# The start of a one-core trunk kernel: token rows on the weight strips' queue, adaptive strips in the order 0, 2, 1, 3, first projections in two halves of the channels

**Profile.** The page is one execution under the profiler, slowest core; times in us unless marked ns, Lnnn a source line. Parts: engine busy times, 40 slices in busy tenths (PEclk is TensorE's granted clock), DMA queues, the critical chain, the costliest instruction groups (busy, mean ns, idle before and its releaser), DMA issues.

```text
span 1617.5 us, 25586 instructions
## 1 busy us (share of the span) xinstructions
PE 1522.1 (94%) x9970; PEld 1046.3 (65%) x9971; DVE 897.1 (55%) x1520; ACT 383.7 (24%) x692; POOL 312.1 (19%) x315
## 2 busy tenths in 40 slices
PE   5999999999999999999999999999999989999792
PEld 2567567567567788888755558888775665555451
DVE  2557848758758889762277766564262223333224
ACT  4442432432432410001133325101101201111012
POOL 0206516416417500000000000000000032222122
PEclk9999999999999999999999999999999979999996
DMA  9803401401411467221101002132546379999994
GB/s 341 328 22 72 129 15 40 130 24 29 130 40 39 157 238 256 79 100 58 53 1 52 18 35 104 53 123 105 190 175 243 103 251 394 393 396 327 396 340 169
DMA packets 110349, 248.61 MB, mean 154 GB/s; under 512 B 5665, under 2 KB 15142, under 8 KB 110274
## 3 DMA queue, kind: packets, MB, share of 16 engines
q1 hardware_dynamic: 86800, 180.60, 31.0%
q0 software_dynamic: 14288, 48.96, 8.5%
q10 hardware_dynamic: 9186, 18.01, 4.1%
HBM read 225.40 MB, written 22.15 MB: 153 GB/s over the span
## 4 chain that ended last, share of the span: by engine, by line
PE 79%; DVE 12%; DMA 5%; issue 2%; ACT 1%; POOL 0%; ACTq 0%; DVEq 0%; POOLq 0%
PE psum L581 26%; PE psum L1276 9%; PE psum L513 9%; PE psum L1295 4%; PE psum L517 3%; PE psum L527 3%; DMA arena<-exp_w_d 3%; PE psum L694 2%; PE psum L1089 2%; PE psum L971 2%; PE psum L828 1%; DVE arena L2383 1%; PE psum L819 1%; PE psum L853 1%; DVE arena L2161 1%
## 5 line engine op out<-in xcount | busy, mean ns | idle before, releaser
L581 PE MATMUL psum<-arena 128*128 128x256 f32 x2128 | 472.4, 380 | 5.5 <-DVE arena L2051 2.1
L581 PEld LDWEIGHTS psum<-arena 128*128 128x128 f32 x2128 | 400.3, 190 | 73.1 <-issue 18.0
L1276 PE MATMUL psum<-arena 128*32 128x256 f32 x2816 | 169.4, 393 | 16.3 <-DMA arena<-exp_w_d 11.3
L1276 PEld LDWEIGHTS psum<-arena 128*32 128x32 f32 x2816 | 96.8, 112 | 82.0 <-issue 26.1
L513 PE MATMUL psum<-arena 128*128 128x512 f32 x320 | 140.4, 593 | 0.0
L513 PEld LDWEIGHTS psum<-arena 128*128 128x128 f32 x320 | 59.3, 189 | 69.5 <-issue 69.2
L1979 DVE SCALAR_TENSOR_TENSOR arena<-arena 128x772 f32<-128x772 f32 (+1 forms) x96 | 101.9, 1062 | 3.4
L2761 DVE TENSOR_TENSOR arena<-arena,psum 128x128 f32<-128x128 f32 x44 | 12.8, 290 | 154.4 <-ACT arena L1823 154.4
L2877 POOL TENSOR_TENSOR arena<-arena 128x512 f32<-128x512 f32 x64 | 90.8, 1425 | 16.0 <-ACT arena L1597 15.9
L2912 POOL IOTA arena<- 128x4 int32 x1 | 0.1, 131 | 448.3 <-DVEq L476 448.3
L2938 POOL DMA_DIRECT2D slots<-arena x92 | 50.0, 545 | 188.0 <-DVE arena L2771 167.5
(11 more groups left out here) (400 smaller groups left out, 2168.6 us busy)
## 6 DMA issues: line engine op xcount, KB each, us to landing
arena<-exp_w_d SPq DMA_DIRECT2D x48, 2048.0 KB, 19.3
arena<-w_in_d SPq DMA_DIRECT2D x22, 2048.0 KB, 7.9
arena<-ada_w_d POOLq DMA_DIRECT2D x8, 2048.0 KB, 8.9
slots<-arena POOLq DMA_DIRECT2D x1, 9216.0 KB, 27.3
arena<-ada_w_d SPq DMA_DIRECT2D x4, 2048.0 KB, 20.6
arena<-decay_rows ACTq DMA_DIRECT2D x16, 512.0 KB, 6.7
arena<-ssd_proj_d SPq DMA_DIRECT2D x4, 2048.0 KB, 8.0
slots<-arena POOLq DMA_DIRECT2D x92, 64.0 KB, 5.0
```

The lines of the kernel that those rows point to most:

```text
L581: ins = mmul(bank((name, at))[:, i * 256:(i + 1) * 256], held[:, k, i * P:(i + 1) * P], passed[:, k, :], start=(p in (1, 5, 6) and i == 0 ...
L1276: ins = mmul(psU[q * R:(q + 1) * R, 0:2 * HF].rearrange("r (w j c) -> r w j c", w=2, c=R), XT[:, k % 2, k // 2, :], by_q[:, :, k, :, q, :] ...
```

**Starting point.**

| what | value |
|---|---|
| profiled execution, span | 1617.5 us |
| timed runs, median | 1627.46 us |
| TensorE busy | 1522.1 us (94%) |
| VectorE busy | 897.1 us (55%) |
| ScalarE busy | 383.7 us (24%) |
| TensorE waits for the first constants until | 14.86 us |

**Reference program.**

```
mod_l = jnp.split((silu(c) @ ada_w + ada_b), 6)         # latent tokens: shift, scale, gate, shift, scale, gate
mod_c = jnp.split((silu(c_ctx) @ ada_w + ada_b), 6)     # context tokens
h = rms_norm(x, norm1_g) * (1.0 + scale) + shift        # x: 512 latent tokens (+ positions), 256 context tokens
p = h @ w_in                                            # 1024 channels in; GLA, Fourier, SSD columns and three gates
out = merge(gla(p), fourier(p), ssd(p)) @ w_out         # residual, second modulated norm,
                                                        # top-2 of 16 experts, final norm
```

**Modification.** The two context tiles and four latent tiles are issued first on SyncE's queue, ahead of the strips, and no longer on ScalarE's. The strips go in the order 0, 2, (B and C weights of group 0), 1, 3. Strips 0 and 2 give shift and scale of channels 0 to 511, so modulation is done in two halves, and the small, B and C projections are accumulated in two halves, the first half between the strips. The dt turn comes after the second half of B. The slot that later holds the sums of `hT` is now free only when the C projection is done, where before strip 2 freed it. Fixed PSUM banks are named for the new order.

```diff
             def mod_part(s):
 
+                j = s % 2
                 pe.wait_ge(*is_free(("modrow", s)))
-                if s == 0:
+                if s < 2:
                     pe.wait_ge(S_("parts_made"), 1)
-                    open_(pe, ("mod",))
+                    open_(pe, ("mod", j), 1, 6 + j, 7 + j)
                 for m in range(4 * s, 4 * s + 4):
-                    ins = mmul(bank(("mod",))[:, 2 * m:2 * m + 2], modrow[:, m * P:(m + 1) * P], parts, start=True, stop=True)
-                if s == 3:
-                    ins.then_inc(is_full(("mod",))[0], 1)
+                    ins = mmul(bank(("mod", j))[:, 2 * m:2 * m + 2], modrow[:, m * P:(m + 1) * P], parts, start=True, stop=True)
+                if s >= 2:
+                    ins.then_inc(is_full(("mod", j))[0], 1)
...
             pe.wait_ge(S_("consts_in"), 16 * 3)
-            spread_pos(0, 5)
-            spread_pos(1, 7)
+            for t in range(TL):
+                spread_pos(t, 4 + t)
             pe.wait_ge(S_("c_padded"), 1)
-            turn_rows(0)
+            for t in range(3):
+                turn_rows(t)
             ada_strip(0)
-            turn_rows(1)
-            spread_pos(2, 2)
-            turn_rows(2)
-            spread_pos(3, 4)
             turn_rows(3)
-            ada_strip(1)
+            mod_part(0)
             turn_rows(4)
-            mod_part(0)
+            ada_strip(2)
             turn_rows(5)
-            ada_strip(2)
-            mod_part(1)
-            ada_strip(3)
             mod_part(2)
-            mod_part(3)
-
-            sums_at[0] = strip_before(len(strips), 2)
-            ways.remove(2)
-            strips.append([[], ("gb1", "b"), 2])
+
             pe.wait_ge(S_("small_in"), 16 * 3)
-            key = ("small",)
-            ps = open_(pe, key, 2, 4, 6)
-            nxt[(0, 8)] = 3
-            for c0, c1, o, made in ((C, NT, 0, "hT_ready"), (0, C, T, "hTc_ready")):
-                for k in range(KD):
-                    pe.wait_ge(S_(made), k + 1)
-                    ins = mmul(ps[0:NSM, o:o + c1 - c0], wsmall[:, k, :], hT[:, k, c0:c1],
-                               start=(k == 0), stop=(k == KD - 1))
-            ins.then_inc(is_full(key)[0], 1)
+            open_(pe, ("small",), 2, 4, 6)
+
+            def small_part(j):
+
+                ps = bank(("small",))
+                for c0, c1, o, made in ((C, NT, 0, "hT_ready"), (0, C, T, "hTc_ready")):
+                    for k in range(4 * j, 4 * j + 4):
+                        pe.wait_ge(S_(made), k + 1)
+                        ins = mmul(ps[0:NSM, o:o + c1 - c0], wsmall[:, k, :], hT[:, k, c0:c1],
+                                   start=(k == 0), stop=(k == KD - 1))
+                if j:
+                    ins.then_inc(is_full(("small",))[0], 1)
...
+            def B_open(g):
+
+                bc[1] = len(strips)
+                bc[0] = strip(pe, [(lambda s: s[:, 0:2048].rearrange("p (k n) -> p k n", k=KD)[:, :, 0:P],
+                                    w_cols(w_in, B0 + g * SN, SN)),
+                                   (lambda s: s[:, 0:2048].rearrange("p (k n) -> p k n", k=KD)[:, :, P:2 * P],
+                                    w_cols(w_in, C0 + g * SN, SN))])[:, 0:2048].rearrange("p (k n) -> p k n", k=KD)
+                open_(pe, ("B", g), 2, 2, 4)
...
-            for i in range(7):
-                B_part(0, i)
-                if i == 1:
-                    pe.wait_ge(*is_free(("small",)))
-                    key = ("dt",)
-                    ps = open_(pe, key, 1, 4, 8)
-                    for t in range(TT):
-                        ins = nc.tensor.transpose(ps[:, t * 64:(t + 1) * 64], dtT[:, t * P:(t + 1) * P],
-                                                  ident[0:2 * SH, 0:2 * SH])
-                    ins.then_inc(is_full(key)[0], 1)
-            project_C(0)
+                strips[bc[1]][1] = ("C", g)
+
+            def first_B(j):
+
+                ps = bank(("B", 0))
+                for o, c0, c1 in ((0, C, NT), (T, 0, C)):
+                    for k in range(4 * j, 4 * j + 4):
+                        ins = mmul(ps[:, o:o + c1 - c0], bc[0][:, k, 0:P], hT[:, k, c0:c1], start=(k == 0), stop=(k == KD - 1))
+                if j:
+                    ins.then_inc(is_full(("B", 0))[0], 1)
+
+            def first_C(j):
+
+                if j == 0:
+                    open_(pe, ("C", 0), 1, 0, 2)
+                for k in range(4 * j, 4 * j + 4):
+                    ins = mmul(bank(("C", 0))[:, 0:T], bc[0][:, k, P:2 * P], hT[:, k, C:NT], start=(k == 0), stop=(k == KD - 1))
+                if j:
+                    ins.then_inc(is_full(("C", 0))[0], 1)
+
+            small_part(0)
+            B_open(0)
+            strips[bc[1]][1] = ("C", 0)
+            ada_strip(1)
+            first_B(0)
+            mod_part(1)
+            ada_strip(3)
+            first_C(0)
+            mod_part(3)
+            sums_at[0] = bc[1]
+            ways.remove(2)
+            strips.append([[], ("gb1", "b"), 2])
+            nxt[(0, 8)] = 3
+            small_part(1)
+            first_B(1)
+            pe.wait_ge(*is_free(("small",)))
+            key = ("dt",)
+            ps = open_(pe, key, 1, 4, 8)
+            for t in range(TT):
+                ins = nc.tensor.transpose(ps[:, t * 64:(t + 1) * 64], dtT[:, t * P:(t + 1) * P], ident[0:2 * SH, 0:2 * SH])
+            ins.then_inc(is_full(key)[0], 1)
+            first_C(1)
...
             sp.dma_start(col, a["cols"]).then_inc(S_("cols_in"), 16)
+            for t in range(TC):
+                sp.dma_start(xs[:, t, :], a["ctx"][0, t * P:(t + 1) * P, :]).then_inc(S_("ctx_in%d" % t), 16)
+            for t in range(TL):
+                sp.dma_start(xs[:, TC + t, :], a["x"][0, t * P:(t + 1) * P, :]).then_inc(S_("x_in%d" % t), 16)
             for n, (pieces, _, slot) in enumerate(strips):
                 before = strip_before(n, slot)
                 if pieces and before >= 0:
...
                     sp.wait_ge(*strip_over(before))
                 for dst, src in pieces:
                     sp.dma_start(dst(ring[slot]), src).then_inc(strip_in[slot], 16)
-                if n == 0:
+                if n == 1:
...
             act.dma_start(self_[0:3 * SH, :], a["sel"]).then_inc(S_("consts_in"), 16)
-            for t in range(TC):
-                act.dma_start(xs[:, t, :], a["ctx"][0, t * P:(t + 1) * P, :]).then_inc(S_("ctx_in%d" % t), 16)
             act.dma_start(row_pos[0:T // GRID_W, :], a["pos"][0:T:GRID_W, 0:D // 2]).then_inc(S_("consts_in"), 16)
             act.dma_start(col_pos, a["pos"][0:P, D // 2:]).then_inc(S_("col_in"), 16)
...
                 run(junk, xs[:, t, :], ACT.Square, accum_out=small[:, t:t + 1]).then_inc(S_("x_ss"), 1)
                 act.wait_ge(S_("x_var"), t + 1)
                 run(small[:, 16 + t:17 + t], small[:, 8 + t:9 + t], ACT.Sqrt).then_inc(S_("x_std"), 1)
-                if t == 2:
-                    mod_out(0)
-                if t == 5:
-                    mod_out(1)
                 if t:
                     rows_out(t - 1)
+                if t == 3:
+                    mod_out(0)
+            mod_out(2)
             rows_out(TT - 1)
-            mod_out(2)
-            mod_out(3)
-
-            act.wait_ge(S_("modA1"), 1)
-            for k in range(KD):
-                run(hT[:, k, 0:C], hT[:, k, 0:C], ACT.Identity, scale=modA[:, 1, k:k + 1], bias=mod[:, k, 1:2])\
-                    .then_inc(S_("hTc_ready"), 1)
+            for j in range(2):
+                if j:
+                    mod_out(1)
+                    mod_out(3)
+                act.wait_ge(S_("modA1"), j + 1)
+                for k in range(4 * j, 4 * j + 4):
+                    run(hT[:, k, 0:C], hT[:, k, 0:C], ACT.Identity, scale=modA[:, 1, k:k + 1], bias=mod[:, k, 1:2])\
+                        .then_inc(S_("hTc_ready"), 1)
...
-            key = ("mod",)
-            dve.wait_ge(*is_full(key))
-            v.tensor_tensor(mod[:, 0:16, :], bank(key)[:, 0:32].rearrange("p (m j) -> p m j", j=2),
-                            c_("ada_b")[:, 0:16].unsqueeze(2).to_broadcast([P, 16, 2]), ALU.add)\
-                .then_inc(is_free(key)[0], 1)
-            dve.wait_ge(*is_free(key))
             for j in range(2):
-                ins = v.scalar_tensor_tensor(modA[:, j, :], mod[:, KD:2 * KD, j], 1.0, c_("norm1"), ALU.add, ALU.mult)
-                if j == 0:
-                    step(ins)
-            ins.then_inc(S_("modA1"), 1)
-            dve.wait_ge(S_("modA1"), 1)
-            for t in range(TC, TT):
-                for half in range(2):
-                    dve.wait_ge(*is_free(("hx", t, half)))
-            for k in range(KD):
-                v.tensor_scalar(hT[:, k, C:NT], hT[:, k, C:NT], modA[:, 0, k:k + 1], mod[:, k, 0:1], ALU.mult, ALU.add)\
-                    .then_inc(S_("hT_ready"), 1)
+                ks = slice(4 * j, 4 * j + 4)
+                key = ("mod", j)
+                dve.wait_ge(*is_full(key))
```

(45 more changed lines are left out.)

**Effect.** About level: a run takes 0.39% more time than it did.

| | before | after |
|---|---|---|
| median, us | 1627.79 (10 runs, lowest 1622.56) | 1631.96 (10 runs, lowest 1629.41) |
| ratio of after to before | | 1.0039 (95% interval 1.0027 to 1.0051) |
| span of the profiled execution, us | 1617.5 | 1634.2 |
| first half (before: the whole) of small starts, us | 43.98 | 38.27 |
| cumulative sums of dt start, us | 72.27 | 82.87 |

The kernel became about 0.4% slower. The ratio is taken over fast runs alone (one of the ten of before, 1669.63 us, is not among them), so it is not the quotient of the two medians, 1.0026.

The account below looks back on a forecast made before the run. Bound first by loads, then TensorE: strip 2 near 25 us plus 37.9 of TensorE work gives 62.9, about 6 more puts the cumulative sums near 69 instead of 72.4, the rest shifted: 1624 us, range 1619 to 1629.

Parts of the forecast that it names:

- GpSimd's sums of `hT`: Beside VectorE's dta, convolution of B and copies, behind TensorE: might take back some of the 3.5 gained; no size given.
- the gain of 3.5 us: At the start of the cumulative sums: near 69 us instead of 72.4.
- its sum: TensorE's work from strip 2 near 25 us through the turn of dt: 37.9 us together, so 62.9.
- the same work, shifted: Everything after the cumulative sums start near 69 us: unchanged work, only moved in time; no separate size.
- as strip 2 lands: In the loads: rows, constants and two strips, about 8.4 MB, suffice to start; strip 2 there near 25 us.
- strongest way to be slower: Strip 2 lands at 30 us, B turn waits for VectorE, sums start near 74, 1630 us; slower by over 0.2%: 0.11.
- the halves of small: Small projection on TensorE, one half after strip 2, one after strip 3 and modulation: 5.2 us each.
- from the turn to the cumulative sums: Chain from the turn of dt to dta: about 6 us remain behind the turn.
- the assumed rate: Load queues up to 40 us: 20 us at 307 and 20 us at 376 GB/s, as before the change.

**Why the prediction was wrong.**

It said 1624 us, 3.5 us faster than before; the time came out at 1631.96 against 1627.79, ratio 1.0039 (1.0027 to 1.0051): slower, where a gain was forecast.

**The main cause: GpSimd's sums of `hT` were moved into VectorE's chain.** The prediction named these sums as something that might take back part of the gain of 3.5 us, but entered them in its sum with nothing. That is the step that failed; they cost more than the gain. Before the change strip 2 freed the slot that holds the sums, and they were made from 52.0 to 60.7 us, nearly all of it while VectorE waited for the turn of dt. The new order puts the B and C weights into that slot, which is free only when the C projection ends, so the sums ran from 77.4 to 87.3 us beside VectorE's last steps to dta and the convolution of B: steps of 0.56, 0.56 and 0.62 us took 2.58, 2.24 and 2.71. TensorE waited 5.56 us for dta. With the weights in another slot and the sums made at 61 to 70 us, and no other loss mended, the kernel took 1626.27 us against 1626.87 (ratio 1.0000, 0.9986 to 1.0014): the loss was gone. Between the two traces the stretch from the turn of dt to the third x projection fell from 36.99 to 31.22 us, by 5.8; the ratios are 0.39% apart, some 6.3 us.

The prediction also closed its sum at the start of the cumulative sums and took everything later as the same work, shifted. That did not hold either: a wait that was taken away there came back one step on. With the sums only held back until dta was ready, the wait ahead of the cumulative sums fell to 1.86 us, but the convolution of B took 11.39 instead of about 4.2, TensorE waited 5.31 us at the turn of B, and the ratio was 1.0070: the cumulative sums started at 75.82 us instead of 82.87, and the kernel was slower still. With only the turn of dt brought forward they started at 73.72, 5.30 us came at the same place, and the ratio was 1.0036.

**Strip 2 was not used when it landed.** The prediction let TensorE's sum begin near 25 us, as strip 2 lands; its own figures (8.4 MB, 307 GB/s for 20 us, then 376) give 26. Strip 2 was used at 31.46: ScalarE's list has the copy of strip 0's sums ahead of the fifth row tile, strip 0 came at 21.93 and took 3.28 us, where the same 16 matmuls took 1.92 elsewhere (the granted clock reads 1.00 there, so the row does not show why), and ScalarE stood still for 3.08 us. With the copy of strip 0's sums moved behind the last row tile, strip 2 ran at 28.68; in the kernel that mends the sums, the place of the turn, the row chain and the gaps together, TensorE waited for its load until 27.66. So some 2.7 us of the 6.5 were the load, the rest the order of work, row turns at the lower clock (1.97 us at 29.56, granted clock 0.50, where 1.09 was usual) and this one execution: in two others of the same start strip 2 ran at 29.52 and 29.87. By itself the freed row chain showed no gain in the time (ratio 1.0043). The prediction's strongest way to be slower, strip 2 landing at 30 us and a time of 1630, comes near the measured time by luck: strip 2 landed by 27.7 us, and the time was lost elsewhere.

**The durations were taken at the higher clock.** The prediction added strip 2 with 1.9 us and the halves of small with 5.2 each; they took 3.64, 7.08 and 7.11. The granted clock was 0.50 of full speed (1.2 of 2.4 GHz) from 30 to 35 us, after a wait of 2.53 us, and 0.73 from 60 to 65, after eight two-column matmuls and a wait of 1.26. With matmuls of constants in the gaps the three took 1.92, 5.38 and 5.42 us, and the ratio was 1.0026 (1.0015 to 1.0037), which is not clear of the 1.0039 of after: seen in the trace, not shown in the time.

**The sum, put right.** Forecast start of the cumulative sums 69, in the trace 82.87. Strip 2 began 6.5 us late; from there to the end of the turn of dt TensorE took 42.2 us instead of 37.9 (the lower clock added 5.1, as 3.64, 7.08 and 7.11 us stand against 1.92, 5.38 and 5.42 with the gaps filled; the other terms came out 0.8 smaller); from the turn to the cumulative sums it took 9.2 instead of 6. That makes 6.5 + 4.3 + 3.2 = 14.0 of 13.9 us. With the sums alone put early the cumulative sums still started at 76.38 us, so the forecast gain needed the other mends too: with the sums, the place of the turn, the row chain and the gaps mended together they started at 69.42 us, where the forecast had them, and the kernel took 1618.16 us, ratio 0.9948 (0.9934 to 0.9962). How much of that last 0.5% belongs to the gaps, to the rows and to the place of the turn was not told apart; some 3.6 of its 8.7 us are left against executions of before at the same mean clock (0.980 or more), by an estimate from three of them.

**What was right.** The loads ran at the assumed rate in the first 20 us (306 GB/s, 307 before), strips 1 and 3 came in time behind the first half (TensorE waits for neither), and the terms of the sum, with what was missing mended, do give 69.

**What stays open.** At the third x projection the profiled runs are 12.8 us apart, the medians of the times 4.2. The profiled run of before (span 1617.5 us) is quicker than all its timed runs, and the second half of small took 7.11 us in this run of after, but 5.41 or 5.42 in three kernels whose work up to there is the same or differs only in slots. So there the clock falls in some executions and not in others. The times of before go with the mean granted clock: of 39 executions on two chips, those at 0.975 took 1626.87 to 1628.78 us, those at 0.980 or 0.981 took 1620.05 to 1623.62. The two kernels with filled gaps lie at 0.978 to 0.983, the other kernels at 0.973 to 0.981; that the filling makes the difference is not shown.

**What to carry to other kernels.**

When a buffer's slot changes, look at what else waits for that slot, and in which engine's idle time its work used to lie: nine to ten microseconds of GpSimd work cost VectorE 1 us where they met its idle stretch, and more than the whole forecast gain beside its critical chain. Follow a removed wait to the next place where the engines meet before counting it as gained. Splitting a stage in two adds waits in front of each half, so take the durations of short pieces behind a wait at both levels of the clock. An engine's list is in order: a copy that waits for a load holds all the rows written behind it.

**What the runs showed of the hardware.**

VectorE steps between tensors in SBUF did not merely slow down beside GpSimd's additions, they waited for them: a copy of 64x16 took 2.28 us beside an addition of 2.35 us, and 0.17 us as the instruction in front of it; in the run after the change three steps ended 0.41, 0.42 and 0.41 us behind the end of a GpSimd addition (at 80.12, 82.39 and 85.03). Memsets beside the same additions kept their 0.70 us, and before the change a step with one input in PSUM kept 0.56 us beside an addition. The Trainium skill, "SBUF — State Buffer", section "SBUF: two separate sides", says that VectorE and GpSimd share one pair of ports as an exclusive lock held for the whole instruction, so that one blocks the other, where the VectorE instruction has two inputs in SBUF or runs in a mode that uses both ports; the trace agrees, with 2.58 us against 0.56 for a step with two inputs in SBUF and 2.28 against 0.17 for the same copy.

TensorE's clock fell to its lower level (0.50 of full speed) after eight matmuls of two columns each and a wait of only 1.26 us in two of the profiled executions (7.11 us for the half of small behind it) and not in three others (5.41 and 5.42). After eight or sixteen such matmuls and a wait of 1.35 or 1.36 us, the first half took 7.08 us in all five kernels of the new order without filled gaps. The Trainium skill, "TensorE: Matmul & The Clock Gate", section "What's actually happening", says that the throttled level is the default and that activity lifts it; the trace agrees in so far as matmuls of constants in the gaps brought the first half of small from 7.08 to 5.38 us.
